# The page gates' set-up of the sample moved into the projection's last column blocks, and the mixer's end in another order

## What was changed

The gathering, turning, summing and suffixing of the log forget values become methods of `FoxInputs` and run inside `project`: GpSimd gathers in its step 103 (`page_step`), TensorE puts its four pieces behind steps 104 to 107, VectorE its copies in its steps 105 to 108. They use buffers of the projection that are free by then (`hs`, `sq`, a piece of `area`, the PSUM tensor `pj_sum`). The index is loaded at the very start. In the fox stage `SET_UP` falls from 9 to 5, and the ring's other four places are filled after slot 6. In the mixer the last four tiles share one `scale_of`, the adds stand elsewhere among the multiplications, and the stores of the gate rows and of `edge` go ahead of the stores of the tiles; the stage `finish` is gone.

```diff
+    def gather_pages(self, pool, logf_pool_d, landed):
+        for k in range(2):
+            pool.indirect_dma_start(self.lf_row[:, k], None, logf_pool_d,
+                                    bass.IndirectOffsetOnAxis(ap=self.index[:, k:k + 1], axis=0)).then_inc(landed, 16)
+
+    def pages_tensor(self, pe, landed):
+        H, consts = self.H, self.consts
+        pe.wait_ge(self.consts_landed, 16)
+        pe.wait_ge(landed, 48)
+        for k in range(2):
+            if k:
+                yield
+                pe.wait_ge(self.lfT_ready, 1)
+            for h in range(H):
+                last = pe.transpose(self.bank[:, h * P:(h + 1) * P],
+                                    self.lf_row[:, k].rearrange("p (n h) -> p h n", h=H)[:, h], consts[:, IDENT])
+            last.then_inc(self.lf_turned, 1)
+        yield
+        pe.wait_ge(self.lfT_ready, 2)
+        pe.wait_ge(self.page_sums_ready, 1)
+        for k in range(2):
+            if k:
+                yield
+                pe.wait_ge(self.rest_read, 1)
+            pe.matmul(self.bank, consts[:, TRI_GT], self.lfT[:, k], start=True, stop=False)
+            for h in range(H):
+                last = pe.matmul(self.bank[:, h * P:(h + 1) * P], self.page_sum_b[:, k, h], consts[:, PAGE_AFTER],
+                                 start=False, stop=(h == H - 1))
+            last.then_inc(self.rest_mm, 1)
+
+    def pages_vector(self, v, dve, landed):
+        H = self.H
+        for k in range(2):
+            if k:
+                yield
+            v.wait_ge(self.lf_turned, k + 1)
+            v.tensor_copy(self.lfT[:, k], self.bank).then_inc(self.lfT_ready, 1)
+            if k == 0:
+                v.wait_ge(landed, 48)
+                dve.link(v, v.reduce_sum(self.page_sum[:], self.lf_row.rearrange("p k (n h) -> p k h n", h=H), AX.X))
+                v.tensor_copy(self.page_sum_b, self.page_sum[:].unsqueeze(3).to_broadcast([P, 2, H, P])
+                              ).then_inc(self.page_sums_ready, 1)
+        for k in range(2):
+            yield
+            v.wait_ge(self.rest_mm, k + 1)
+            v.tensor_copy(self.rest[:, 4 * k:4 * k + 4].rearrange("p b h g -> p h b g"),
+                          self.bank.rearrange("p (h b g) -> p h b g", h=H, g=PAGES)).then_inc(self.rest_read, 1)
...
-    SET_UP = 9
+    SET_UP = 5
...
-            pool.dma_start(index[:], index_d).then_inc(lf_landed, 16)
-            pool.wait_ge(lf_landed, 16)
-            for k in range(2):
-                pool.indirect_dma_start(lf_row[:, k], None, logf_pool_d,
-                                        bass.IndirectOffsetOnAxis(ap=index[:, k:k + 1], axis=0)).then_inc(lf_landed, 16)
...
-            for k in range(2):
-                yield 3 + k
-                v.wait_ge(lf_turned, k + 1)
-                v.tensor_copy(lfT[:, k], e_ps[:]).then_inc(lfT_ready, 1)
-            v.wait_ge(lf_landed, 48)
-            dve.link(v, v.reduce_sum(page_sum[:], lf_row.rearrange("p k (n h) -> p k h n", h=H), AX.X))
-            v.tensor_copy(page_sum_b, page_sum[:].unsqueeze(3).to_broadcast([P, 2, H, P])).then_inc(sums_ready, 1)
-            yield 7
-            v.wait_ge(own_landed, 16 * (4 + COLS))
-            for k in range(2):
-                if k:
-                    yield 8
-                v.wait_ge(rest_mm, k + 1)
-                v.tensor_copy(rest[:, 4 * k:4 * k + 4].rearrange("p b h g -> p h b g"),
-                              e_ps[:].rearrange("p (h b g) -> p h b g", h=H, g=PAGES)).then_inc(rest_read, 1)
-            v.wait_ge(rest_read, 2)
             dve.link(v, v.memset(e_o, 0.0))
             v.sem_inc(rest_ready, 1)
             yield SET_UP
+            v.wait_ge(own_landed, 16 * (4 + COLS))
+            v.wait_ge(rest_read, 2)
...
-            yield 2
-            pe.wait_ge(consts_landed, 16)
-            pe.wait_ge(lf_landed, 48)
-            for k in range(2):
-                if k:
-                    yield 4
-                    pe.wait_ge(lfT_ready, 1)
-                for h in range(H):
-                    last = pe.transpose(e_ps[:, h * P:(h + 1) * P],
-                                        lf_row[:, k].rearrange("p (n h) -> p h n", h=H)[:, h], ident)
-                last.then_inc(lf_turned, 1)
-            yield 6
-            pe.wait_ge(lfT_ready, 2)
-            pe.wait_ge(sums_ready, 1)
-            for k in range(2):
-                if k:
-                    yield 8
-                    pe.wait_ge(rest_read, 1)
-                pe.matmul(e_ps[:], consts[:, TRI_GT], lfT[:, k], start=True, stop=False)
-                for h in range(H):
-                    last = pe.matmul(e_ps[:, h * P:(h + 1) * P], page_sum_b[:, k, h], consts[:, PAGE_AFTER],
-                                     start=False, stop=(h == H - 1))
-                last.then_inc(rest_mm, 1)
...
-        norms = ([(0, YT)], [(0, 4), (4, 6), (6, 8)])
+        norms = ([(0, YT)], [(0, 4), (4, 8)])
...
+            sp.wait_ge(conv_ready, second.two0 + (FF_TILES + 2) * second.nb)
+            sp.dma_start(p_edge_d, edge[:]).then_inc(gates_stored, 16)
+            sp.dma_start(s_gate_d, s_gate).then_inc(gates_stored, 16)
             for m in range(YT, YT + second.yt):
                 store_y(m)
-            sp.dma_start(s_gate_d, s_gate).then_inc(gates_stored, 16)
-            sp.wait_ge(gates_stored, 16)
+            sp.wait_ge(gates_stored, 32)
+            sp.wait_ge(copied, copied_count)
+            sp.wait_ge(new_rows, new_rows_count)
...
             scale_of(second, 0)
-            normed(0)
-            add(second, TRIPS - 1, 5)
-            normed(1)
-            add(second, TRIPS - 1, 6)
-            normed(2), normed(3)
-            add(second, TRIPS - 1, 7)
+            for n in range(3):
+                normed(n)
+                add(second, TRIPS - 1, n + 5)
+            normed(3)
             scale_of(second, 1)
-            normed(4), normed(5)
-            scale_of(second, 2)
-            normed(6), normed(7)
+            for n in range(4, 8):
+                normed(n)
...
+    page_step = begins[2 * NB - 2]
...
-        ser = sb("ser", [P, ALL_TILES, G])
+        ser = mag
...
+        fox.page_buffers(hs[:].rearrange("p k n -> p (k n)"), sq[:].rearrange("p k n -> p (k n)"),
+                         area[:, at_xT:at_xT + 2 * fox.H * P], sum_ps[:])
...
+            pool.dma_start(fox.index[:], index_d).then_inc(lf_landed, 16)
...
+                if n == page_step:
+                    pool.wait_ge(h_ready, ALL_TILES - 1)
+                    pool.wait_ge(h_hi_ready, ALL_TILES - 1)
+                    pool.wait_ge(lf_landed, 16)
+                    fox.gather_pages(pool, logf_pool_d, lf_landed)
...
+                if n == page_step + 2:
+                    v.wait_ge(squared, ALL_TILES)
+                    v.wait_ge(summed, ALL_TILES)
+                if n >= page_step + 2:
+                    next(paging, None)
+            for _ in paging:
+                pass
...
-def finish(nc, edge, p_ffn_d, copied, copied_count, new_rows, new_rows_count):
-
-    with ExitStack() as ctx:
-        stored = ctx.enter_context(nc.semaphore("fi_stored"))
-        block = ctx.enter_context(nc.Block())
-
-        @block.sync
-        def _(sp):
-            sp.dma_start(p_ffn_d, edge[:]).then_inc(stored, 16)
-            sp.wait_ge(stored, 16)
-            sp.wait_ge(copied, copied_count)
-            sp.wait_ge(new_rows, new_rows_count)
+                if n == page_step + 1:
+                    pe.wait_ge(mean_ready, ALL_TILES)
+                if n >= page_step + 1:
+                    next(paging, None)
```

48 lines of the change are left out of this document (28 added, 20 removed).

## The program it belongs to

```
lf_past = logf_pool[page_table].reshape(b, S, H)
suffix  = lax.cumsum(lf_past, axis=1, reverse=True) - lf_past
s_past  = einsum('bthe,bshe->bhts', q, past_k) * SCALE + suffix + cn
p       = softmax(concatenate([s_past, s_new])); o = p @ [past_v, v]
```

## Baseline

| | us |
|---|---|
| median of 3 runs | 3110.17 (3109.69 to 3111.78) |
| the profiled execution, its own time | 3106.94 |
| its span, first to last instruction | 3105.2 |
| mean granted TensorE clock | 0.977 of full |
| TensorE busy | 2927.2 (94%) |
| VectorE / ScalarE / GpSimd busy | 1611.8 / 967.0 / 759.6 |

### Profiler output for the unedited kernel

The page is one execution under the profiler, slowest core; times in us unless marked ns, Lnnn a source line. Parts: engine busy times, 40 slices in busy tenths (PEclk is TensorE's granted clock), DMA queues, the critical chain, the costliest instruction groups (busy, mean ns, idle before and its releaser), DMA issues. The chain is left out here.

```text
span 3105.2 us, 44498 instructions
## 1 busy us (share of the span) xinstructions
PE 2927.2 (94%) x15777; PEld 2464.5 (79%) x15777; DVE 1611.8 (52%) x3051; ACT 967.0 (31%) x2010; POOL 759.6 (24%) x570
## 2 busy tenths in 40 slices
PE   8999999979889899879979999999998999999997
PEld 5888889845455799768779999999996888888886
DVE  5113311268677788757555554455557444444445
ACT  4223321256565456533331111222113111111112
POOL 4001100035444355422202211112221111122210
PEclk9999999989899999989989999999999999999999
DMA  4555334567775443267551111111113411111101
GB/s 142 177 204 183 114 136 142 134 183 221 207 202 155 136 125 96 73 199 226 198 204 41 41 41 65 58 41 41 41 55 128 144 41 41 41 54 54 54 14 56
DMA packets 237238, 349.80 MB, mean 113 GB/s; under 512 B 75321, under 2 KB 172122, under 8 KB 231119
## 3 DMA queue, kind: packets, MB, share of 16 engines
q1 hardware_dynamic: 236151, 325.40, 33.5%
q0 software_dynamic: 944, 22.61, 2.0%
HBM read 283.14 MB, written 93.97 MB: 121 GB/s over the span
## 5 line engine op out<-in xcount | busy, mean ns | idle before, releaser
L2746 POOL TENSOR_TENSOR cm_dn_lo<-cm_dn_raw,cm_dn_hi 128x1024 fp32r<-128x1024 f32 x44 | 108.3, 2482 | 975.5 <-ACT cm_dn_hi L2795 975.5
L3483 PE MATMUL pj_acc<-pj_w_hi,pj_h_hi 128*128 128x480 f32 (+3 forms) x896 | 334.5, 373 | 0.9 <-DVE pj_h_lo L3358 0.9
L3484 PE MATMUL pj_acc<-pj_w_lo,pj_h_hi 128*128 128x480 f32 (+3 forms) x896 | 332.9, 372 | 0.0
L3485 PE MATMUL pj_acc<-pj_w_hi,pj_h_lo 128*128 128x480 f32 (+3 forms) x896 | 332.7, 371 | 0.0
L3039 PE MATMUL cm_g_ps<-cm_h_hi,cm_up_hi 128*128 128x344 f32 (+1 forms) x880 | 310.5, 353 | 11.2 <-DVE cm_h_lo L2851 10.9
L3041 PE MATMUL cm_g_ps<-cm_h_hi,cm_up_lo 128*128 128x344 f32 (+1 forms) x880 | 309.1, 351 | 0.0
L3039 PE MATMUL cm_u_ps<-cm_h_hi,cm_up_hi 128*128 128x344 f32 (+1 forms) x880 | 308.3, 350 | 0.0
L3040 PE MATMUL cm_g_ps<-cm_h_lo,cm_up_hi 128*128 128x344 f32 (+1 forms) x880 | 308.3, 350 | 0.0
L3041 PE MATMUL cm_u_ps<-cm_h_hi,cm_up_lo 128*128 128x344 f32 (+1 forms) x880 | 308.1, 350 | 0.0
L3040 PE MATMUL cm_u_ps<-cm_h_lo,cm_up_hi 128*128 128x344 f32 (+1 forms) x880 | 307.2, 349 | 0.0
L3364 DVE TENSOR_TENSOR pj_w_lo<-area,pj_w_hi 128x480 fp32r<-128x480 f32 (+3 forms) x112 | 75.6, 697 | 381.8 <-ACT pj_w_hi L3320 381.8
(11 more groups left out here) (460 smaller groups left out, 6526.7 us busy)
## 6 DMA issues: line engine op xcount, KB each, us to landing
area<-in_w_up SPq DMA_DIRECT2D x44, 1024.0 KB, 6.6
fp_kv_low<-in_fox_kv SPq DMA_DIRECT2D x168, 256.0 KB, 3.0
area<-in_fox_kv SPq DMA_DIRECT2D x88, 256.0 KB, 2.9
cm_dn_raw<-in_w_down SPq DMA_DIRECT2D x44, 512.0 KB, 3.6
out_s_win<-in_cache POOLq DMA_DIRECT2D x8, 2047.0 KB, 8.6
proj_a<-area SPq DMA_DIRECT2D x48, 240.0 KB
sp_raw<-proj_b SPq DMA_DIRECT2D x16, 640.0 KB, 4.0
area<-in_w_a SPq DMA_DIRECT2D x10, 960.0 KB, 6.9
```

What stands on the lines that cost most here:

```text
L2746: pool.tensor_tensor(dn_lo[:, s], dn_raw[:, s], dn_hi[:, s].bitcast(F32), ALU.subtract).then_inc(dn_ready, 1)
L3483: pe.matmul(out, h_hi[:, k, place(t)], w_hi[:, j % 2, k, 0:wide], start=(k == 0), stop=False)
L3484: pe.matmul(out, h_hi[:, k, place(t)], w_lo[:, j % 2, k, 0:wide], start=False, stop=False)
L3485: last = pe.matmul(out, h_lo[:, k, place(t)], w_hi[:, j % 2, k, 0:wide], start=False, stop=(k == KT - 1))
```

## Timing with the edit

The edit hardly moved the run time (+0.26%).

The changed kernel takes 3121.12 us (median of 10 runs, 3116.92 to 3125.35), the kernel before on the same chip 3111.31 us (10 runs, 3107.68 to 3116.42). The ratio is 1.0026, with a 95% interval of 1.0018 to 1.0034: slower, by 5.6 to 10.6 us. (The ratio is estimated from all runs; the quotient of the two medians is 1.0032, 9.8 us, inside that interval.) The profiled execution of the changed kernel took 3118.87 us, with a span of 3116.7 us against 3105.2 before: 11.5 us more where the sum had 6.9.

The account below looks back on a forecast made before the run. TensorE was taken to bound the projection, the engines each other in the fox stage, VectorE's last multiplications and the stores the end. +17.3 - 7 - 3.4 = +6.9 us gave a median of 3117.1 us, range 3111 to 3125.

Parts of the forecast that it names:

- the sum: Whole kernel: 17.3 us lost in the projection, 7 gained in the fox stage, 3.4 at the end; +6.9 us.
- Part 1: Projection: added page work, TensorE's waits and slower clock make it 17.3 us longer (12.8 + 3.5 + 1).
- The two waits: Projection: TensorE waits 5.7 us for `consts` behind step 104, then 5.6 us for VectorE's first copy behind step 105.
- the clock: Projection: TensorE's slower clock after the waits costs 1 us, between 0 and 4.7 (all of step 106 at half speed).
- Part 2: Fox stage: with the page set-up gone its first slots get 7 us shorter, bounds 4 and 12.
- the sum's lower bound: Fox stage: gain of only 4 us if the own score costs its whole 3.9 us in the ring.
- The half microsecond of clock: Fox stage: TensorE's shorter wait for `fp_m_tok` also saves 0.5 us of slow clock.
- Part 3: Mixer's end: VectorE ends 1.2 us earlier and `finish` is gone; 3.4 us less, bounds 2 and 4.
- two slow steps: Rival, projection: TensorE at 1.2 GHz through steps 106 and 107, each 4.7 us more; sum +15.3, 3125.5; chance 0.14.
- the full fox gain of 12: Rival, fox stage: gain of 12 us in place of 7; sum +1.9, 3112.1, no change to be told; chance 0.17.
- the copy was late: Rival, projection: VectorE's first copy isn't late, block 6's weights being there by about 553; sum +0.3 or -3.7; chance 0.09.
- the stores did not collide: Rival, mixer's end: colliding stores cut the gain there to 2 us, all 1.4 later; inside the range, no own chance.

Follow-up runs that it names:

- tensor_kept_busy: The changed kernel with 20 useless products on TensorE's list ahead of each of its two waits in the projection; median 3117.95 us, ratio 1.0016.
- own_later_only: The kernel before with VectorE's three own-score and gate instructions at slot 10 behind the second reduction, SET_UP = 10; median 3107.02 us, ratio 0.9973.

## Afterwards

### Why the prediction was right, and where its terms were off

**Part 1, 17.3 forecast, 19.1 measured.** The two waits, their places, their releasers and their order came as worked out. TensorE resumed at 559.56 where 559.1 was forecast: slice 0 of block 6 was split at 558.30 instead of 557.70, its weights having been issued 0.3 us later; why the rest came later isn't shown. The products took 1.67 us a group against 1.74. The term that was too small was the clock, 1 us against about 2.3 (6.8 + 0.8 us for the second transposes and step 106, where 4.7 + 0.5 was the full-clock time, as tensor_kept_busy has it). Its bounds, 0 to 4.7, held it. That a slow step 105 costs nothing was right: it ended at 554.9 and the wait took the rest.

**Part 2, 7 forecast, 5.9 in the trace.** From the key part to the end of `fp_m_tok` 5.0 us were to be saved: 9.7 before, 4.6 now, 5.1. The key part itself was to come 1.8 us earlier and came 0.8 (19.1 to 18.4 us late). Ahead of it the ring stood as feared in the sum's lower bound: the own score, at 664.11 to 667.9, stands ahead of slot 6's maxima, and TensorE's waits for ScalarE's exponentials in the first slots sum to 11.1 us where they were 5.1. These two rows give them for the 70 us from the stage's start, after and then before:

```profile
PE fp_s L913 <- ACT fp_s L816: 11.1, 10, 2.5
```

```profile
PE fp_s L901 <- ACT fp_s L804: 5.1, 6, 1.0
```

The half microsecond of clock did not come: the wait ahead of L968 is 3.14 us, under the 5 named in the prediction, but the clock was low at other places, 0.57 in 670 to 675. Ahead of the key part the eight products of L953 took 3.09 us (from 675.12) where they had taken 1.94 (from 657.92, L941): these 1.15 us, behind a wait of 2.5 us that the own score's place had made, are what the key part lacks of its 1.8. What no term of mine contained is that a long wait in this stage costs something later on too. In the changed kernel that is about 2 us (none to 4): its measured terms sum to +9.9, and its ratio of 1.0026 is 8.1 us (5.6 to 10.6).

**Part 3, 3.4 forecast, 3.3 measured.** VectorE ends 1.4 us earlier by its own count (16.2 us from the first `scale_of` to the end, 17.5 before; 1.2 forecast), and the span ends 3.3 us behind it where it was 5.2. The last tile store is the last transfer, and the four stores did not hinder each other: a median of 2.7 us to landing, 2.6 for all eight.

**The sum.** The terms gave +6.9 and would with measured sizes give +9.9; the trace's 11.5 holds 1.6 more from stages that the change leaves alone, and the medians differ by 9.8. The forecast of 3117.1 was 4 us under the median of 3121.1, of which 1.8 are part 1 and 1.1 part 2; the rest lies in what executions differ by, the median of before too having come out 1.1 higher in these runs. By the ratio the kernel is 8.1 us slower, 1.2 from the forecast, and that this is so close is in part luck: parts 1 and 2 were both forecast too favourably, and the effect that no term contained works the other way. The rivals: two slow steps did not happen; the full fox gain of 12 did not either; the copy was late, by exactly the split named; the stores did not collide.

### What to carry to other kernels

Before work is moved into a stage where TensorE never waits, find for each piece what stands ahead of its partner in the other engine's own list: here one weight split, held by a late load, made 5 us of work cost 19, and one column block later it cost 4.6. And before moving work out of a crowded stage, look whether another order of the same instructions frees the point that is waited for; three VectorE instructions placed behind the awaited one were worth 8.4 us, while leaving out the whole page set-up was worth 10.9, of which the mixer's end is 3 to 4. A long idle time of TensorE between stretches of work can cost more than its own length, as one did here, and that can be tried out cheaply by filling it with products nobody reads.

### What the runs showed of the hardware

Waits of 5.9 and 4.6 us in a stretch of dense products were followed by 2.7 and 4.5 us at 1.2 GHz, and the clock was back at 2.4 GHz behind them. TensorE busy with useless products through a wait (4.09 us for 20, then no idle time) kept 2.4 GHz. In the fox stage 24 such products in an idle time of 8.3 us made the whole kernel 6.5 us faster (3.7 to 9.3), which I had not expected by this size. The fox stage, with nothing changed in it, took 408.3 us at a granted clock of 0.94 and 420.2 at 0.91. One more: the same VectorE instruction on 128x4 elements took 1.18 us in the traces before and after the change and 0.17 us in own_later_only. In the former GpSimd was busy throughout, as the earlier trace rows show for 670 to 675. In own_later_only the instruction, at 663.93, falls into a stretch in which GpSimd (the fifth of the busy times) does nothing:

```profile
663.00:665.00 2.00, 1.35 (x13) 0.87 (x13) 1.90 (x6) 1.96 (x8) 0.00 (x0) 1.00 0.74 147
```

The other way round, VectorE's scaling of the own score, on 128x32 elements, took 0.18 us before, at 665.97, where GpSimd was idle until 667.67. In own_later_only it took 1.90 us, from 668.79 to 670.69, beside a cast of GpSimd from 668.77 to 670.65: the small instruction ended when GpSimd's did.
